# One turn of a doubling inverse reduced to a corner and moved behind the next product

### What is the reference?

```python
def gated_delta_rule(q, k, v, g, beta):
    ...
    kb = k * beta[..., None]
    lower = jnp.where(strict, jnp.einsum('bhnid,bhnjd->bhnij', kb, k) * decay, 0.0)
    eye = jnp.eye(GDN_CHUNK, dtype=q.dtype)
    rhs = jnp.concatenate([v * beta[..., None], kb * jnp.exp(g)[..., None]], axis=-1)
    sol = lax.linalg.triangular_solve(lower + eye, rhs, left_side=True, lower=True,
                                      unit_diagonal=True)
    u, w = sol[..., :DV], sol[..., DV:]
    ...
    def step(S, inp):
        qg_c, kd_c, u_c, w_c, intra_c, a_c = inp
        v_new = u_c - jnp.einsum('bhik,bhkv->bhiv', w_c, S)
        o_c = (jnp.einsum('bhik,bhkv->bhiv', qg_c, S)
               + jnp.einsum('bhij,bhjv->bhiv', intra_c, v_new))
        S = S * a_c[..., None, None] + jnp.einsum('bhik,bhiv->bhkv', kd_c, v_new)
        return S, o_c
```

### What does the change do?

Level five turns only the new 32x32 corner of the first block pair, by one small product per chunk, into free columns of bank 1, and ScalarE copies the ten corners in one instruction (`corner_turned`). The turn now stands behind level six's first product `z6` instead of ahead of it, and the sums of the mix norm stand behind the turn. The last GB piece is laid as its LOW half behind `rz4` and its HIGH half behind `ttr4`, where it had been whole behind `rz4`.

```diff
@@ -1229,12 +1229,13 @@
 
         ROUNDS = ["ktr", "grow", "vtr", "gk", "gq", "mtr", "ttr0"]
         for n in range(1, LEVELS):
-            ROUNDS += [f"z{n}", f"rz{n}"] + ([f"ttr{n}"] if n < LEVELS - 1 else [])
+            ROUNDS += [f"z{n}"] + ([f"ttr{n - 1}"] if n == LEVELS - 1 else []) + [f"rz{n}"]
+            ROUNDS += [f"ttr{n}"] if n < LEVELS - 2 else []
         LAST_Z, HALF = f"z{LEVELS - 1}", 1 << (LEVELS - 1)
         BLOCKS = [slice(b, min(b + 32, C)) for b in range(0, C, 32)]
         PAIR_Z = f"z{LEVELS - 2}"
         CORNERS = [(BLOCKS[0], BLOCKS[1]), (BLOCKS[2], BLOCKS[3])]
-        FULL_TURNS = ("ttr0", f"ttr{LEVELS - 2}")
+        LAST_TURN = f"ttr{LEVELS - 2}"
         ACT_R = [r for r in ROUNDS if r in ("ktr", "grow") or r.startswith("ttr")]
         DVE_R = [r for r in ROUNDS if r == "grow" or r not in ACT_R]
 
@@ -1415,10 +1416,14 @@
                 for g in range(3):
                     if prev in ACT_R:
                         pe.wait_ge(gdn_act, at(ACT_R, h, prev, g))
-                    if prev in DVE_R:
+                    if prev in DVE_R and name != LAST_TURN:
                         pe.wait_ge(gdn_dve, at(DVE_R, h, prev, g))
                     if prev == "ktr":
                         pe.wait_ge(kraw_done, h * 3 + g + 1)
+                    if name == LAST_TURN:
+                        pe.wait_ge(proj_dve, by_dve(h, GB, 2))
+                    if name == "r" + LAST_Z:
+                        pe.wait_ge(gdn_dve, at(DVE_R, h, LAST_Z, g))
                     if name == "ttr0":
                         pe.wait_ge(t0_done, h * 3 + g + 1)
                     if name == "grow":
@@ -1438,8 +1443,10 @@
                             m = nc.tensor.transpose(o, mT[0:C, c, :], ident[0:C, 0:C])
                         elif name == "ttr0":
                             m = nc.tensor.transpose(o, tI[0:C, c, :], ident[0:C, 0:C])
-                        elif name in FULL_TURNS:
-                            m = nc.tensor.transpose(o, rT[0:C, c, :], ident[0:C, 0:C])
+                        elif name == LAST_TURN:
+                            b, q = CORNERS[0]
+                            m = nc.tensor.matmul(bank[1][q, 32 * c:32 * c + 32], rT[0:C, c, q], ident[0:C, b], start=True,
+                                                 stop=True)
                         elif name.startswith("ttr"):
                             for b in BLOCKS:
                                 m = nc.tensor.matmul(o[b, b], rT[0:C, c, b], ident[0:C, b], start=True, stop=True)
@@ -1541,20 +1548,21 @@
                 rnd(h, "ttr0")
                 fills = {"z1": [(GC, 2)], "rz1": [(UU, 0)], "ttr1": [(UU, 1, LOW)], "z2": [(UU, 1, HIGH)],
                          "rz2": [(UU, 2, LOW)], "ttr2": [(UU, 2, HIGH)], "z3": [(GB, 0, LOW)], "rz3": [(GB, 0, HIGH)],
-                         "ttr3": [(GB, 1, LOW)], "z4": [(GB, 1, HIGH)], "rz4": [(GB, 2)]}
+                         "ttr3": [(GB, 1, LOW)], "z4": [(GB, 1, HIGH)], "rz4": [(GB, 2, LOW)], "ttr4": [(GB, 2, HIGH)]}
                 for n in range(1, LEVELS):
                     for name in (f"z{n}", f"rz{n}"):
                         rnd(h, name)
                         for part in fills.get(name, ()):
                             fill(h, *part)
-                    if n < LEVELS - 1:
+                        if name == LAST_Z:
+                            rnd(h, LAST_TURN)
+                            pe.wait_ge(sq_done, h + 1)
+                            pe.wait_ge(proj_dve, by_dve(h, GB))
+                            sum_pieces(pe, h, "mix", sq[0], bones)
+                    if n < LEVELS - 2:
                         rnd(h, f"ttr{n}")
                         for part in fills.get(f"ttr{n}", ()):
                             fill(h, *part)
-                    if n == 5:
-                        pe.wait_ge(sq_done, h + 1)
-                        pe.wait_ge(proj_dve, by_dve(h, GB))
-                        sum_pieces(pe, h, "mix", sq[0], bones)
                 scan(h, last)
                 if last:
                     for n in range(18, 21):
@@ -1727,6 +1735,12 @@
                 act.wait_ge(s_wout[k // 2], 16)
                 nc.scalar.activation(w_out_hi[:, k, :], w_out_raw[:, k, :], ACT.Copy).then_inc(wo_hi_done, 1)
 
+            def corner_turned(h):
+                b, q = CORNERS[0]
+                act.wait_ge(gdn_done, at(ROUNDS, h, LAST_TURN, 2))
+                nc.scalar.activation(tI[q, :, b], bank[1][q, 0:32 * NC].rearrange("p (a b) -> p a b", a=NC),
+                                     ACT.Copy).then_inc(gdn_act, 3)
+
             def early_high(t):
 
                 part = [a.rearrange("p (b k) c -> p b k c", b=2)[:, :, 0:3, :]
@@ -1759,7 +1773,10 @@
                 gc_piece(1)
                 gc_piece(2)
                 for n in range(1, LEVELS - 1):
-                    grp(h, f"ttr{n}", tI)
+                    if n < LEVELS - 2:
+                        grp(h, f"ttr{n}", tI)
+                    else:
+                        corner_turned(h)
                     if not last and n in (3, 5):
                         kind = Q if n == 3 else K
                         hi_part(SLOT[kind], use(h, kind))
```

### Where does the old version spend its time?

One profiled execution on the slowest core, in us unless ns is written; L12 is line 12 of the kernel. 1 busy time (PEld: TensorE's weight loads), 2 busy tenths in 40 slices (PEclk: granted clock), 3 DMA queues, 4 the chain that ended last, 5 costly groups with the idle time before them and its releaser, 6 DMA issues. The chain is left out here.

```text
span 1285.7 us, 25720 instructions
## 1 busy us (share of the span) xinstructions
PE 1242.0 (97%) x10870; PEld 1072.7 (83%) x10870; DVE 898.5 (70%) x1077; ACT 722.0 (56%) x919; POOL 168.9 (13%) x140
## 2 busy tenths in 40 slices
PE   7999999999999999899979999999999999999987
PEld 6989899999988998678877888888888888888863
DVE  6655557445645556443368898988989898898868
ACT  7251336134514442442236788887787878888744
POOL 0020111021102110400011111111111101111000
PEclk9999999999999999899978999999999999999999
DMA  8101011111001101255318999999999999999988
GB/s 215 50 17 36 19 34 34 36 35 34 26 28 35 33 19 55 80 229 197 148 55 311 380 371 396 380 389 385 400 384 382 396 388 388 380 382 388 371 320 320
DMA packets 38217, 273.98 MB, mean 213 GB/s; under 512 B 8163, under 2 KB 8419, under 8 KB 25844
## 3 DMA queue, kind: packets, MB, share of 16 engines
q1 hardware_dynamic: 28484, 251.67, 52.0%
q0 software_dynamic: 9216, 16.80, 3.4%
q10 hardware_dynamic: 432, 4.27, 0.9%
HBM read 260.11 MB, written 29.36 MB: 225 GB/s over the span
## 5 line engine op out<-in xcount | busy, mean ns | idle before, releaser
L970 DVE TENSOR_TENSOR w_lo<-w_raw,w_hi 128x2048 fp32r<-128x2048 f32 x192 | 432.4, 2286 | 37.4 <-ACT w_hi L751 36.9
L751 ACT ACTIVATE w_hi<-w_raw 128x2048 fp32r<-128x2048 f32 x192 | 360.6, 1916 | 79.0 <-DMA w_raw<-in_w_up 54.3
L1319 PE MATMUL bank<-xn_hi,p_hi 128*128 128x364 f32 (+1 forms) x672 | 232.0, 345 | 4.6 <-DVE xn_lo L1847 2.5
L1321 PE MATMUL bank<-xn_hi,p_lo 128*128 128x364 f32 (+1 forms) x672 | 216.7, 322 | 0.0
L1320 PE MATMUL bank<-xn_lo,p_hi 128*128 128x364 f32 (+1 forms) x672 | 216.2, 322 | 0.0
L604 PE MATMUL bank<-w_hi,xgT_hi 128*128 128x512 f32 x512 | 206.3, 403 | 2.9 <-DVE xgT_lo L1028 2.9
L606 PE MATMUL bank<-w_hi,xgT_lo 128*128 128x512 f32 x512 | 201.5, 393 | 0.0
L605 PE MATMUL bank<-w_lo,xgT_hi 128*128 128x512 f32 x512 | 200.9, 392 | 0.0
L1319 PEld LDWEIGHTS bank<-xn_hi,p_hi 128*128 128x128 f32 x672 | 127.4, 190 | 7.6 <-DVE xn_lo L1847 2.8
L1320 PEld LDWEIGHTS bank<-xn_lo,p_hi 128*128 128x128 f32 x672 | 127.9, 190 | 0.3
L1321 PEld LDWEIGHTS bank<-xn_hi,p_lo 128*128 128x128 f32 x672 | 127.3, 189 | 0.0
(11 more groups left out here) (269 smaller groups left out, 1875.8 us busy)
## 6 DMA issues: line engine op xcount, KB each, us to landing
w_raw<-in_w_down SPq DMA_DIRECT2D x32, 2048.0 KB, 10.0
w_raw<-in_w_gate SPq DMA_DIRECT2D x31, 2048.0 KB, 10.8
w_raw<-in_w_up SPq DMA_DIRECT2D x31, 2048.0 KB, 9.9
p_raw<-in_w_tiles SPq DMA_DIRECT2D x28, 512.0 KB, 3.6
arena<-y_rows SPq DMA_DIRECT2D x8, 1024.0 KB, 13.7
arena<-in_tokens SPq DMA_DIRECT2D x10, 416.0 KB
w_out_raw<-in_w_out SPq DMA_DIRECT2D x4, 1024.0 KB, 9.6
arena<-in_tokens SPq DMA_DIRECT2D x8, 512.0 KB, 4.3
```

What stands on the lines that cost most here:

```text
L751: nc.scalar.activation(w_hi[m][:, half], wraw[m if raw is None else raw][:, half], ACT.Copy).then_inc(hi_done[m], 1)
L970: nc.vector.tensor_tensor(w_lo[m][:, half], wraw[m if raw is None else raw][:, half], w_hi[m][:, half].bitcast(F32), ALU.subtract).then_in ...
L1319: nc.tensor.matmul(out[:, 0:n], p_hi[slot][:, k, :], hi, start=(k == 0), stop=False)
L1321: m = nc.tensor.matmul(out[:, 0:n], p_lo[slot][:, k, :], hi, start=False, stop=(k == KD - 1))
```

### How fast was the old version?

| what | value |
|---|---|
| time, median of 3 runs | 1290.89 us (1286.02 to 1295.06) |
| time of the profiled execution | 1287.59 us |
| its span | 1285.7 us |
| TensorE matmul busy | 1242.0 us, 97% |
| VectorE busy | 898.5 us, 70% |
| ScalarE busy | 722.0 us, 56% |
| GpSimd busy | 168.9 us, 13% |
| mean granted TensorE clock | 0.985 of full speed |

### What was predicted before the run?

The prediction took the scan's start to be bound by ScalarE's chain up to the logs, not by TensorE alone. Delays of 3 x 1.5 + 1.3 = 5.8 us, less a little for overlap, gave 1295.5 us, between 1288 and 1302.

### Did it help?

Change in run time: +0.91%.

The changed kernel took 1300.55 us (median of 7 runs, 1297.43 to 1306.50) against 1289.06 us for the kernel before (median of 7). The ratio is 1.0091, 95% interval 1.0070 to 1.0112: slower by 11.5 us. The profiled execution took 1300.82 us, with a span of 1298.9 us, 13.2 us above the span before.

What follows compares the result with a forecast made beforehand.

Steps and rivals of the forecast that it cites:

- VectorE's order: Before level five's copy: the delayed GB piece, its VectorE product and the 1.22 us low part end 1.05 us later.
- ScalarE's chain: Ahead of the scan: ScalarE runs back to back up to the logs the scan waits for, 1.53 us in the last head.
- both delays: Low part ending 1.05 us later, corner's turn only after level six's product: scan about 1.5 us later, last head 1.3.
- The sum of 5.8 us: Later scan start over all four heads: 3 x 1.5 + 1.3 = 5.8 us.
- less TensorE work can't give the loss back: Ahead of the scan: TensorE's sum falls perhaps 0.7 us a head, without gain since TensorE idles while it waits.
- The "little" taken off for overlap: An unsized amount subtracted from the 5.8 us for waits that overlap.
- The corner's turn at 0.5 to 0.9 us: Level five's turn: ten small turns estimated at 0.5 to 0.9 us replace the full turn of 1.32 us.
- The strongest way to the other side: VectorE's delay smaller, corner's turn ready early: each head saves 0.9 us and the kernel takes 1287 us.

### Why was the prediction right, and what it left out?

**The outcome and its cause.** The change made the kernel 11.5 us slower. The main cause is VectorE's order: level four's turn now holds up the second half of the last GB piece, so VectorE takes it out, and splits a weight for 1.22 us (the low part), when level five's product already waits for its copy. With that one split put behind level five's rounds the loss was 4.2 us, so 7.3 of the 11.5 us went, part of it as clock. Nearly all of the loss, 12.0 of the 13.2 us between the two profiled spans, lies in four stretches of some 10 us, one per head, between level five's first product and the scan.

Three costs add up there, read from the second head where each could be seen alone: 8.30 us before; 8.97 us with all three parts of the change but VectorE's low part out of the way, at full clock; 10.10 us with the low part in the way, at full clock (two dummy products filled TensorE's wait; the kernel then took 1295.76 us); 11.93 us as changed, with the granted clock at 0.72. So the later corner copy costs 0.67 us, VectorE's order 1.13 us, and the lower TensorE clock 1.83 us. The other heads fit: with the dummy products the last head took 10.78 us at a clock of 0.97, 1.74 us over the kernel before, where the first two costs make 1.80. Against 10.10 us in the first three heads and 10.78 us in the last, the changed kernel's 10.93, 11.93, 12.16 and 11.66 us give the clock 5.6 us of the 12.0. The first two costs make 7.1 us, and 0.8 us is off because the kernel before had a pause of its own in the third head.

A second reading agrees. Each run lists the mean granted clock of its whole span, and over 83 runs of eight kernels, each set against the mean of its own kernel, a mean clock lower by 0.001 went with 0.75 us more (standard error 0.10). The changed kernel's mean clock was 0.9753 against 0.9824 in 14 later runs of the kernel before, which makes an estimated 5.3 us. By the same slope, with 0.67 us a head for the corner's copy, the kernel with the low part out of the way should lose 4.3 us (measured 4.2); with 1.13 us a head for VectorE's order, the one with only the piece in two halves 5.3 us (measured 6.1).

**That the kernel would lose, by way of VectorE's order: right.** The prediction said that level four's turn now holds up the second half of the last GB piece by 0.9 us, and with it the low part behind which level five's copy stands, 1.05 us in all. The copy moved from 0.58 to 1.69 us behind level five's first product, 1.11 us later, and TensorE stood idle 1.41 us. With the piece in two halves alone, and nothing else changed, the kernel took 1294.19 us against 1288.10 us; with the low part put behind level five's rounds the changed kernel fell from 1300.55 to 1292.27 us.

**That ScalarE's chain (turn copy, high part, table load, logs) sets the scan's start: right at full clock only.** The prediction read this wait from the last head, 1.53 us. In the second head of the kernel before there was no wait: the logs ended at 271.42 and the scan's first product followed TensorE's other work at 271.61, so up to 0.19 us of a later chain costs nothing there. The prediction put the chain 1.5 us later through both delays. At full clock they moved the scan by 0.67 + 1.13 = 1.80 us, and the scan's first product waited 0.57 us for the logs. In the changed kernel's own second head that wait isn't there: the logs ended at 276.82, and TensorE, at the lower clock, came to the scan only at 277.95. The chain of cause had moved to TensorE's own queue.

**The sum of 5.8 us: too small by half, and the missing term is the clock.** At full clock its two delays make the 7.1 us above, not far from 5.8, and the lower clock adds some 5 us that the prediction had at nothing. The prediction wrote that less TensorE work can't give the loss back since TensorE idles while it waits, and stopped there. It didn't ask what the wait does to the work behind it. The six sums behind the turn took 3.84 us for 1.93, the corner's turn 1.27 us for 0.82. The range of 1288 to 1302 us held the time, but only near its upper end, and no term of the prediction stood for that end: that it was wide enough is luck. From the 1290.89 us that it started from, it forecast 4.6 us more; measured were 11.5. The "little" taken off for overlap had the wrong sign.

**The corner's turn at 0.5 to 0.9 us for the full turn's 1.32: right in size (0.82 us), wrong as a saving.** In the old place, with the piece whole, it took 1.24 us, as it waits for VectorE's subtraction group by group, as the full turn did with 1.32 us. Alone it made the kernel no faster: 1290.78 us, against 1289.12 us, ratio 1.0017 (1.0004 to 1.0030).

**The strongest way to the other side**, 0.9 us gained per head, asked for an early corner turn. The turn was never early: behind level six's product it can't start before level five's subtraction and that product are done.

The page "TensorE: Matmul & The Clock Gate" of the Trainium skill, section "What's actually happening", says that the chip grants the array one of two rates by how busy it has been. The trace agrees: 1.93 against 3.84 us for the same six sums. The same page's "Terms" puts the penalty at the time at the lower clock times one half. By that the 6.7 us at the lower clock in the second head would be an estimated 3.4 us; measured were 1.83 us. TensorE reached the products behind level six (276.98 in the changed kernel, 274.31 with the dummy products) 2.56 us later, counted from level five's second product; some 0.7 us of that took up time in which the scan would have waited for ScalarE anyway.

**What stays open** is which work tips the clock. It fell with the idle and the full turn in its old place (piece in two halves alone), without the idle in the new order (piece whole, third head), and in two heads with the corner's turn in the old place. It stayed up in three heads of four with the new order, the halves and a wait of 0.27 us, but in the fastest of ten executions. In the kernel before, the clock was full in the first three of these stretches of its one profile, and every edit tried here brought it down in some head. Neither the idle alone nor the order alone decides. Why the kernel with the piece whole was 4.3 us slower than the one with the halves and the low part later (1296.57 and 1292.27 us) was not settled either. Their mean clocks, 0.9770 and 0.9803, make an estimated 2.5 us of it, and in its one profile the former paused for 0.97 and 1.54 us in two heads, with nothing shown that it waited for.

### What carries over to other kernels?

When a transfer or product is moved later on one engine, follow it into the other engines' program order: an unrelated step (here a 1.22 us weight split) that waits for it will stand in front of the critical one, so move the two together. In this kernel a stretch of narrow products with short waits held TensorE's clock only just; price an added wait with the wide products behind it at the lower clock as well, and look at the granted clock by stretch before and after. A smaller instruction saves little on an engine that waits in groups for another one (here 1.24 us for 1.32), so check first what ends last.

### What did the runs show of the hardware?

Over the same ten chunks, narrow products of TensorE took about the same time whatever the number of blocks: 80 records in four blocks per chunk took 0.91 us (level four's turn), 40 records in two blocks 0.82 us (level five's first product), and 20 records in one block 0.82 us (the corner's turn). One block in place of four took a tenth less.

Adding 1.3 us of wide dummy work per head in a wait made the changed kernel faster, 1295.76 us for 1300.55, as its granted clock fell less.

TensorE's granted clock fell to 0.50 and the same six sums took 3.84 us for 1.93, behind an idle of 1.41 us (second head of the changed kernel). They took 3.84 us as well with no idle above 0.2 us in the rounds before (the third head with the last GB piece whole and the corner's turn in its new place).

The table load on ScalarE took 1.28 us, and the next activation began 1.30 us after the load had started (274.07 and 275.37 in the changed kernel's second head). The Trainium skill's "ScalarE: Activation LUTs", section "What ACT_TABLE_LOAD costs", gives about 1283 ns for the load itself, and the trace agrees. It adds a drain of about 1380 ns for a switch to a different set; here 0.02 us lay between the load's end and the next activation.
